# Running sums of the gates' logarithms in a gated linear attention: a prefix scan on VectorE in place of float32 triangular matmuls

**Profile.** One profiled execution on the slowest core, in us unless ns is written; L12 is line 12 of the kernel. 1 busy time (PEld: TensorE's weight loads), 2 busy tenths in 40 slices (PEclk: granted clock), 3 DMA queues, 4 the chain that ended last, 5 costly groups with the idle time before them and its releaser, 6 DMA issues. The chain is left out here.

```text
span 4452.6 us, 74044 instructions; the slowest of 8 cores (4413.6 to 4452.6 us)
## 1 busy us (share of the span) xinstructions
PE 4043.3 (91%) x24753; PEld 2222.0 (50%) x24753; DVE 1775.6 (40%) x3320; ACT 1876.5 (42%) x2751; POOL 991.8 (22%) x1087
## 2 busy tenths in 40 slices
PE   5999899999899998998999999959998899999994
PEld 2444443344444444544433344538567576586672
DVE  4666666642332213666666632342112111121134
ACT  3587788842331213677788832321111111111112
POOL 0132333333200000122333333241111111111201
PEclk8999999999999999999999999979999999999997
DMA  5000121132474341001121032527887777888887
GB/s 131 1 14 16 34 51 32 31 66 40 101 180 95 86 90 52 1 14 25 30 47 38 26 64 40 128 49 137 147 151 146 140 140 141 147 155 156 165 183 226
DMA packets 116476, 390.97 MB, mean 88 GB/s; under 512 B 19184, under 2 KB 30960, under 8 KB 97904
## 3 DMA queue, kind: packets, MB, share of 16 engines
q0 software_dynamic: 65008, 275.09, 34.8%
q1 hardware_dynamic: 51072, 110.65, 7.7%
HBM read 576.98 MB, written 49.61 MB: 141 GB/s over the span
## 5 line engine op out<-in xcount | busy, mean ns | idle before, releaser
L979 ACT ACTIVATE PT<-ps 128x1024 bf16<-128x1024 f32 x1024 | 1022.9, 1034 | 281.9 <-PE ps L767 281.7
L2191 PE MATMUL ps<-xgT,wgu_t 128*128 128x256 bf16 (+1 forms) x7168 | 850.1, 283 | 86.9 <-issue 59.3
L2191 PEld LDWEIGHTS ps<-xgT,wgu_t 128*128 128x128 bf16 x7168 | 709.2, 99 | 228.9 <-issue 93.2
L2262 ACT ACTIVATE sge<-ps 128x304 f32<-128x304 f32 x448 | 166.8, 421 | 751.8 <-PE ps L2191 710.6
L2213 PE MATMUL ps<-wdn_t,aT 128*128 128x512 bf16 x2016 | 443.4, 379 | 3.4 <-DVE yst L2303 3.4
L2327 DVE TENSOR_TENSOR aT<-ps,sge 128x304 bf16<-128x304 f32 x448 | 191.9, 469 | 631.8 <-PE ps L2191 611.0
L1553 PE MATMUL ps<-hT,wm_t 128*128 128x512 bf16 x1536 | 362.9, 379 | 0.0
L2213 PEld LDWEIGHTS ps<-wdn_t,aT 128*128 128x128 bf16 x2016 | 195.3, 98 | 233.0 <-issue 7.1
L1745 PE MATMUL ps<-hT,wf_t 128*128 128x512 bf16 x1408 | 304.7, 379 | 0.0
L1580 ACT ACTIVATE sg<-ps,vec 128x512 bf16<-128x512 f32 x192 | 131.7, 687 | 353.7 <-PE ps L1553 352.9
L1553 PEld LDWEIGHTS ps<-hT,wm_t 128*128 128x128 bf16 x1536 | 150.3, 98 | 181.3 <-issue 0.2
(11 more groups left out here) (296 smaller groups left out, 6395.5 us busy)
## 6 DMA issues: line engine op xcount, KB each, us to landing
wgu_t<-wE POOLq DMA_DIRECT2D x112, 1024.0 KB
wdn_t<-wEd POOLq DMA_DIRECT2D x112, 512.0 KB
wf_t<-wF POOLq DMA_DIRECT2D x22, 1024.0 KB, 9.0
ropeAt<-ropeA SPq DMA_DIRECT2D x40, 512.0 KB, 4.1
wm_t<-wM POOLq DMA_DIRECT2D x48, 384.0 KB, 4.8
xrb<-x SPq DMA_DIRECT2D x19, 512.0 KB, 5.7
xra<-x SPq DMA_DIRECT2D x16, 512.0 KB, 9.7
x<-xrb SPq DMA_DIRECT2D x16, 512.0 KB, 6.4
```

Of the source, the lines that this page charges most:

```text
L979: e.activation(out=t.PT[sl % 3][:], in_=src, func=AF.Exp, scale=scale).then_inc(s.ex.h, 1)
L2191: ins = e.matmul(ps[banks[2 * v + i]][:, 0:b - a], wv[:, v, c, k, :], t.xgT[:, k, a:b], start=(k == 0), stop=(k == 7))
L2262: e.activation(out=t.sge[n % 3][:, 0:HALF], in_=ps[GU_BANKS[ch % 2][i]][:, 0:HALF], func=AF.Silu).then_inc(s.es.h, 1)
```

**Timings so far.**

| what | value |
|---|---|
| median of 3 runs | 4453.44 us (4442.82 to 4489.15) |
| the profiled execution, its own time | 4454.21 us |
| span of the profiled core (slowest) | 4452.6 us |
| busy over the span: PE, PEld, DVE, ACT, POOL | 4043.3, 2222.0, 1775.6, 1876.5, 991.8 us |
| attention exponentials (PT<-ps, ACT), 1024 of them | 1022.9 us busy, 1034 ns each; idle before them 281.9 us, ended by PE |

**Task.**

```python
la_f = heads(log_sigmoid(c_af @ w_c_af_up + b_c_af) / 16, 4)   # log decay, forward
la_b = heads(log_sigmoid(c_ab @ w_c_ab_up + b_c_ab) / 16, 4)   # and backward
...
def gla_chunked(q, k, v, log_a):        # S_t = diag(a_t) S_(t-1) + k_t^T v_t, o_t = q_t S_t
    b = cumsum(log_a, axis=tokens of a chunk)     # inclusive
    q_t, k_t = q * exp(b), k * exp(-b)
    scores = where(causal, q_t @ k_t.T, 0)
    intra = scores @ v
    b_last = b[last token of the chunk]
    state = exp(b_last) * state + (k * exp(b_last - b)).T @ v
    inter = q_t @ (state entering the chunk)
    return intra + inter
oc = gla(q, k, v, la_f) + flip(gla(flip(q), flip(k), flip(v), flip(la_b)))
```

**Change tried.**

- The gate projection has its operands swapped, so that its output has features on the partitions and tokens on the columns; it is one matmul of 512 columns instead of four of 128.
- `gcu` moves from TensorE to VectorE: one `tensor_tensor_scan` over the softplus tile, now 4 chunks of 129 columns. Its step is state = (state + softplus) * keep, where `keep` is 0 in the first column of each chunk and 1 elsewhere, so the sum starts anew in every chunk.
- A new item `gcu_c` on VectorE subtracts from each chunk the value at column 64 (forward; for the backward direction the sum itself is subtracted from that value), and writes the softplus tile. It stands first in its slot.
- The two exponentials on ScalarE read this tile from SBUF instead of the sums in PSUM; `eg` has 516 columns instead of 512. The decay factors are taken from columns of `eb` and `eg`, and the memsets of their middle columns are left out.
- `gcu` no longer takes PSUM bank 5. The separate mask tensor, its load and its casts at the start are left out, and some tiles have other addresses.

```diff
@@ -83,11 +83,8 @@
     P[full, np.arange(128)] = 1.0
     c["permA"] = P
     s = np.arange(128)
-
-    f = (s[:, None] <= s[None, :]).astype(np.float32) - (s[:, None] <= 63)
-    b = (s[:, None] >= s[None, :]).astype(np.float32) - (s[:, None] >= 64)
-    f[:, 63], b[:, 64] = s <= 63, s >= 64
-    c["trif"], c["trib"] = f, b
+    c["trif"] = (s[:, None] <= s[None, :]).astype(np.float32)
+    c["trib"] = (s[:, None] >= s[None, :]).astype(np.float32)
     c["sut"] = (s[:, None] < s[None, :]).astype(np.float32)
     names = CONST_NAMES
     return np.ascontiguousarray(np.stack([c[n] for n in names], 1)), names
...
@@ -216,9 +211,9 @@
 
 
 
-SP, CU, TR, SC = 0, 1, 2, 3
+SP, TR, SC = 0, 1, 2
 SE, SL, EQ, EK = 0, 1, 2, 3
-DC, DD, MQ, QT, MK, KC, M1, M2 = range(8)
+CS, CX, DC, QT, DD, KC, M1, M2 = range(8)
 
 
 def make_sems(K, es, nc):
...
@@ -310,12 +304,17 @@
     t.kTc = at("kTc", [128, T], BF16, 110016)
     t.vtok = at("vtok", [128, NT, 128], BF16, 115136)
     t.oT = at("oT", [128, T], F32, 119232)
-    t.sp = at("sp", [128, 512], F32, 127424)
-    t.eb = at("eb", [128, 512], F32, 129472)
-    t.eg = at("eg", [128, 512], F32, 131520)
-    t.kt = at("kt", [128, 512], BF16, 133568)
-    t.qt = ring("qt", 2, [128, 512], BF16, 134592, 1024)
-    t.ktok = at("ktok", [128, 4, 128], BF16, 136640)
+
+
+
+    t.sp = at("sp", [128, 4, 129], F32, 127424)
+    t.cs = at("cs", [128, 4, 129], F32, 17024)
+    t.ends1 = at("ends1", [128, 4, 129], BF16, 19104)
+    t.eb = at("eb", [128, 4, 129], F32, 129504)
+    t.eg = at("eg", [128, 4, 129], F32, 131584)
+    t.kt = at("kt", [128, 512], BF16, 133664)
+    t.qt = ring("qt", 2, [128, 512], BF16, 134688, 1024)
+    t.ktok = at("ktok", [128, 4, 128], BF16, 136736)
     t.ms = ring("ms", 2, [128, 4, 128], BF16, 140736, 1024)
     t.Sst = ring("Sst", 2, [128, 128], F32, 142848, 512)
     t.Sbf = ring("Sbf", 2, [128, 128], BF16, 143872, 256)
@@ -524,6 +523,7 @@
             put(c + 1, "gsp_x", n + 1)
             put(c + 2, "gsp_l", n + 1)
             put(c + 3, "gcu", n + 1)
+            put(c + 4, "gcu_c", n + 1)
             put(c + 4, "gcu_q", n + 1)
             put(c + 5, "gcu_d", n + 1)
             put(c + 5, "gcu_k", n + 1)
@@ -565,7 +565,7 @@
             put(s + 5, "ya", p, 0)
             put(s + 5, "ya", p, 1)
 
-    rank = {"got": 0, "gst": 3, "rec": 2, "ev": 2}
+    rank = {"gcu_c": -1, "got": 0, "gst": 3, "rec": 2, "ev": 2}
     for s in table:
         table[s].sort(key=lambda it: rank.get(it[0], 0 if it[0].endswith("_e") else 1))
     return table
...
@@ -620,6 +620,11 @@
 
     h, k = n // 8, n % 8
     return (h, 0, k) if k < 4 else (h, 1, 7 - k)
+
+
+def columns(n):
+
+    return (slice(0, 128), 0, 128) if step_of(n)[1] else (slice(1, 129), 128, 0)
 
 
 def state_before(n, q):
@@ -848,19 +853,8 @@
             if n == 0:
                 e.wait_ge(s.gct.h, s.gct.at(4, l))
             take(5)
-            for q in range(4):
-                ins = e.matmul(ps[5][:, TT(q)], t.cT[:, TT(gi * 4 + q)], t.wup[:, d, :], start=True, stop=True)
-            ins.then_inc(s.gpe.h, 1)
+            e.matmul(ps[5][:], t.wup[:, d, :], t.cT[:, TB(gi)], start=True, stop=True).then_inc(s.gpe.h, 1)
             free[5] = (s.gac.h, s.gac.at(4 * n + SE, l))
-        elif kind == "gcu":
-            n = a[0]
-            d = step_of(n)[1]
-            take(5)
-            e.wait_ge(s.gac.h, s.gac.at(4 * n + SL, l))
-            for q in range(4):
-                ins = e.matmul(ps[5][:, TT(q)], t.sp[:, TT(q)], t.cst[:, 3 + d, :], start=True, stop=True)
-            ins.then_inc(s.gpe.h, 1)
-            free[5] = (s.gac.h, s.gac.at(4 * n + EK, l))
         elif kind == "gtr":
             n = a[0]
             take(5)
@@ -993,23 +987,25 @@
             e.activation(out=t.rsb[:], in_=t.rsb[:], func=AF.Exp, scale=-0.5).then_inc(s.aac.h, 1)
         elif kind == "gsp_x":
             n = a[0]
-            e.wait_ge(s.gpe.h, s.gpe.at(4 * n + SP, l))
-            e.activation(out=t.sp[:], in_=ps[5][:], func=AF.Exp, scale=-1.0).then_inc(s.gac.h, 1)
+            e.wait_ge(s.gpe.h, s.gpe.at(3 * n + SP, l))
+            if n:
+                e.wait_ge(s.gac.h, s.gac.at(4 * (n - 1) + EK, l))
+            e.activation(out=t.sp[:, :, 1:129], in_=ps[5].rearrange("p (j c) -> p j c", j=4), func=AF.Exp, scale=-1.0).then_inc(s.gac.h, 1)
         elif kind == "gsp_l":
             n = a[0]
             e.wait_ge(s.gac.h, s.gac.at(4 * n + SE, l))
-            e.activation(out=t.sp[:], in_=t.sp[:], func=AF.Ln, bias=ones, scale=1.0).then_inc(s.gac.h, 1)
+            e.activation(out=t.sp[:, :, 1:129], in_=t.sp[:, :, 1:129], func=AF.Ln, bias=ones, scale=1.0).then_inc(s.gac.h, 1)
         elif kind == "gcu_q":
             n = a[0]
-            e.wait_ge(s.gpe.h, s.gpe.at(4 * n + CU, l))
-            if n:
-                e.wait_ge(s.gdv.h, s.gdv.at(8 * (n - 1) + QT, l))
-            e.activation(out=t.eb[:], in_=ps[5][:], func=AF.Exp, scale=-1.0 / 16, bias=t.lnsc[:, 0:1]).then_inc(s.gac.h, 1)
+            own = columns(n)[0]
+            e.wait_ge(s.gdv.h, s.gdv.at(8 * n + CX, l))
+            e.activation(out=t.eb[:, :, own], in_=t.sp[:, :, own], func=AF.Exp, scale=-1.0 / 16, bias=t.lnsc[:, 0:1]).then_inc(s.gac.h, 1)
         elif kind == "gcu_k":
             n = a[0]
             if n:
                 e.wait_ge(s.gpo.h, s.gpo.at(n - 1, l))
-            e.activation(out=t.eg[:], in_=ps[5][:], func=AF.Exp, scale=1.0 / 16).then_inc(s.gac.h, 1)
+                e.wait_ge(s.gdv.h, s.gdv.at(8 * (n - 1) + DD, l))
+            e.activation(out=t.eg[:], in_=t.sp[:], func=AF.Exp, scale=1.0 / 16).then_inc(s.gac.h, 1)
         elif kind == "gf_e":
             h, gi, b = a
             i = final_index(h, gi)
@@ -1091,6 +1087,11 @@
             e.memset(t.ms[0][:], 0.0)
             e.memset(t.ms[1][:], 0.0)
             e.memset(t.ends[:], 1.0)
+            e.memset(t.sp[:], 0.0)
+            if l == 0:
+                e.wait_ge(s.ini.h, s.ini.at(1))
+                e.memset(t.ends1[:, :, 1:129], 1.0)
+                e.memset(t.ends1[:, :, 0:1], 0.0)
             e.memset(t.cT[:], 1.0).then_inc(s.gct.h, 1)
         elif kind == "gc_e":
             tb, b = a
@@ -1189,41 +1190,55 @@
                 elif h:
                     e.wait_ge(s.gdv.h, s.gdv.at(8 * (8 * h - 1 - gi) + QT, l))
                 e.tensor_copy(out=(t.qTc, t.kTc)[which][:, TB(gi)], in_=ps[b][:]).then_inc(s.gqk.h, 1)
+        elif kind == "gcu":
+            n = a[0]
+            e.wait_ge(s.gac.h, s.gac.at(4 * n + SL, l))
+            if n:
+                e.wait_ge(s.gdv.h, s.gdv.at(8 * (n - 1) + CX, l))
+            else:
+                e.wait_ge(s.gct.h, s.gct.at(0, l))
+            flat = [x[:].rearrange("p j c -> p (j c)") for x in (t.cs, t.sp, t.ends1)]
+            e.tensor_tensor_scan(flat[0], flat[1], flat[2], 0.0, ALU.add, ALU.mult).then_inc(s.gdv.h, 1)
+        elif kind == "gcu_c":
+            n = a[0]
+            d = step_of(n)[1]
+            e.wait_ge(s.gdv.h, s.gdv.at(8 * n + CS, l))
+            x = [t.cs[:], t.cs[:, :, 64:65].to_broadcast([128, 4, 129])]
+            e.tensor_tensor(out=t.sp[:], in0=x[d], in1=x[1 - d], op=ALU.subtract).then_inc(s.gdv.h, 1)
         elif kind == "gcu_d":
             n = a[0]
             h, d, gi = step_of(n)
-            mid, end, other = ((63, 127, 0), (64, 0, 2))[d]
-            tiles = t.eb[:].rearrange("p (j c) -> p j c", j=4)
+            own, end = columns(n)[:2]
             e.wait_ge(s.gac.h, s.gac.at(4 * n + EQ, l))
             if n >= 2:
                 e.wait_ge(s.gss.h, s.gss.at(4 * (n - 1) - 1, l))
 
-            e.tensor_copy(out=t.ends[:, d, 4 * gi + 1:4 * gi + 5], in_=tiles[:, :, end]).then_inc(s.gdv.h, 1)
-            e.wait_ge(s.gdv.h, s.gdv.at(8 * n + DC, l))
-            e.scalar_tensor_tensor(out=t.dec[:, d, 4 * gi:4 * gi + 4], in0=t.ends[:, d, 4 * gi + other:4 * gi + other + 4], scalar=128.0, in1=tiles[:, :, mid],
-                                   op0=ALU.mult, op1=ALU.mult).then_inc(s.gdv.h, 1)
-            e.wait_ge(s.gdv.h, s.gdv.at(8 * n + DD, l))
-            e.memset(tiles[:, :, mid:mid + 1], float(128.0 ** -0.5)).then_inc(s.gdv.h, 1)
-            e.wait_ge(s.gdv.h, s.gdv.at(8 * n + MQ, l))
+            e.tensor_copy(out=t.ends[:, d, 4 * gi + 1:4 * gi + 5], in_=t.eb[:, :, end]).then_inc(s.gdv.h, 1)
             e.wait_ge(s.gqk.h, s.gqk.at(h * 8 + gi * 2, l))
             if n >= 2:
                 e.wait_ge(s.gout.h, s.gout.at(n - 2, l))
-            e.tensor_tensor(out=t.qt[n % 2][:], in0=t.qTc[:, TB(gi)], in1=t.eb[:], op=ALU.mult).then_inc(s.gdv.h, 1)
+            out, x = [z.rearrange("p (j c) -> p j c", j=4) for z in (t.qt[n % 2][:], t.qTc[:, TB(gi)])]
+            e.tensor_tensor(out=out, in0=x, in1=t.eb[:, :, own], op=ALU.mult).then_inc(s.gdv.h, 1)
         elif kind == "gcu_t":
             n = a[0]
-            mid = (63, 64)[step_of(n)[1]]
+            h, d, gi = step_of(n)
+            start = columns(n)[2]
+            other = (0, 2)[d]
+
```

(39 more changed lines are left out.)

**Predicted.** In the mixer stretches the engines meet in every slot and none alone sets the pace. 4453 us - 32 for the removed matmuls + 4 for later VectorE = 4425 us, range 4395 to 4460 us.

**Effect.** The edit cost 2.0% of the run time.

The changed kernel takes 4549.16 us in the median (4528.99 to 4569.32), 1.0196 times the kernel before, 95% interval 1.0103 to 1.0288: about 87 us slower. (The two medians by themselves are 96 us apart; the means of the runs, 4461.8 and 4549.2, are 87 us apart.) The profiled execution took 4569.32 us, its span is 4567.7 us (slowest core).

What follows compares the result with a forecast made beforehand.

Steps and rivals of the forecast that it cites:

- the chain just fits: Each mixer step: 1.4 to 2.1 us of VectorE scan and subtraction fits beside ScalarE's two exponentials, 2.06 us, after the logarithm.
- strongest way to the slower side: VectorE reaches the scan late, ScalarE stands 0.7 us more a step; 45 us of stalls outweigh 32: 4466 us.
- gain of 32 us: Mixer steps: removing 64 float32 matmul groups, at most 61 us of TensorE, wins half a microsecond a step, 32 us.
- 4 us for a later VectorE: Mixer stretches: TensorE already waits 23.5 us a layer for VectorE's accumulator copy; later VectorE adds 4 us.
- bound on the scan: VectorE scan over 516 elements, without a profile row: bounded by one and two passes like the 0.69 us product, 0.7 to 1.4 us.

**Why the prediction was wrong.**

The main cause of the loss is one wait. In each of the 64 steps (32 a layer, each 4 chunks of one head and direction) ScalarE's exponential `eb`, which needs the running sums, came up in ScalarE's program order before VectorE had made them: ScalarE stood 70.2 us for them in all, against 13.7 us for the matmuls before, the attention exponentials behind it were late, and TensorE's wait for those rose from 52.7 to 163.5 us. The kernel before with a scan and a subtraction added whose result nobody awaited took 1.0002 times its old time (interval 0.9991 to 1.0013); with only the wait of `eb` added to that it took 1.0179 times (1.0157 to 1.0201), against 1.0196 (1.0103 to 1.0288) for the change itself. The changed kernel with `eb` and what follows it one slot later took 0.9972 times the time before (0.9954 to 0.9990).

- **The step that failed: "the chain just fits".** The prediction set the 2.06 us that ScalarE has from two attention exponentials against 1.4 to 2.1 us of scan and subtraction. Both durations were right: 1.02 us an exponential, 1.23 + 0.69 = 1.92 us for the two on VectorE. But the chain is more than its operations. VectorE does its work in order too, and reached the scan 0.98 us after the logarithm had ended and the subtraction 0.32 us after the scan; with 0.09 us of hand-over the chain took 3.32 us. ScalarE was ready for `eb` after 2.23 us on average (2.04 of work, 0.19 of other idle time), and 3.32 - 2.23 = 1.1 us is what it stood a step. The prediction put the new work mostly into VectorE's idle time, at a busy share of 50 to 65%. But idle time is not at hand when it is needed: of the 0.98 us before the scan VectorE itself was idle for 0.40, with items ahead of the scan that waited, mostly for a matmul of TensorE.
- **Named and ranked too low.** The prediction's strongest way to the slower side was this very mechanism, at 0.7 us more a step and 4466 us; slower by over 1% had 0.06. The wait grew by (70.2 - 13.7) / 64 = 0.9 us a step, and there was next to no gain to set it off against: the kernel lost 87 us for 56.5 us more of that wait. With the wait alone 58.7 us more of it made the mixer stretches 64.7 us longer. What is over after the change fits TensorE's lower clock, which the prediction did not have (at most 36 us, worked out below).
- **The gain of 32 us was mis-sized.** With the scan and subtraction cut to a few columns, so that `eb` waited only 7.6 us in all, the kernel was 0.9987 times the one before (0.9974 to 1.0000): about 6 us. With the full work and `eb` one slot later it was about 12. The prediction had itself counted 10.9 us of ScalarE in that half of a step, more than TensorE has there, and should have ended there: where ScalarE sets the pace, time taken from TensorE turns into waiting for ScalarE (101.3 us instead of 52.7 with the short scan).
- **The 4 us for a later VectorE were not there.** TensorE's wait for VectorE's copy of the accumulator was 46.7 us before and 44.8 us after, and 122 us of unawaited VectorE work had no price.
- **The bound on the scan held.** The prediction bounded it by 0.7 to 1.4 us from one and two passes; it took 1.23 us. Subtraction and scan over the same 516 columns took 693 and 1227 ns, 534 ns apart, 1.03 ns a column. The Trainium skill ("DVE: opcode table, instruction layouts, handler registers and perf-mode slots", section 6) says that the built-in scan runs at half throughput, and its page "VectorE: DVE Perf Modes" (section "The TRN2 errata — SBUF-src ops pay a fixed extra latency per instruction") gives (N + 151) / 0.96 ns for a float32 `tensor_tensor` add. By these pages an estimate for one pass is 695 ns, and for the scan with N doubled 1232 ns; the trace agrees with both.

**What stays open.** How much of the 87 us is the lower clock was not isolated; the traces bound it. By their records of the granted clock TensorE stood at 1.2 GHz for 121 us of the two mixer stretches after the change, 49 us before, 64 us with the wait alone and 49 us with `eb` one slot later. A microsecond at that level loses at most half a microsecond of work, so an estimate is at most (121 - 49) / 2 = 36 us of the 87.3 after the change, and at most 8 us of the 64.7 with the wait alone.

**What to carry to other kernels.**

When work moves from one engine to another, ask first where its result is awaited: count the time that the consumer has, in its own program order, against the whole chain on the new engine, with the in-order wait before each link and not only the durations. If it does not fit, move the consumer a slot later before judging the change; here this alone took the ratio from 1.0196 to 0.9972. Work that nobody waits for was free at 122 us, and one wait of 1.1 us a step cost 80 us; and 61 us of work taken from TensorE, which waits for ScalarE anyway, bought 6 to 12 us.

**What was not expected of the hardware.**

TensorE's granted clock fell after a standstill. Behind one of 2.90 us, for an attention exponential that `eb` had made late, the matmuls of 512 columns went on at 0.38 us and then, 1.4 us later, took 0.59 to 0.63 us, until about 533 us (timeline of the changed kernel):

```profile
528.36 0.38 PE L772 MATMUL ps<-qb,khB 128*128 128x512 bf16 x1
...
529.96 0.63 PE L772 MATMUL ps<-qb,khB 128*128 128x512 bf16 x1
...
530.38 0.63 PE L792 MATMUL ps<-PT,VbB 128*128 128x512 bf16 x1
...
533.93 0.38 PE L772 MATMUL ps<-qb,khB 128*128 128x512 bf16 x1
```

Stretches of the same time (from:to, length, busy us and instructions of PE, PEld, DVE, ACT, POOL, then granted clock, DMA share, GB/s):

```profile
528.00:532.00 4.00, 3.50 (x13) 1.49 (x14) 2.29 (x5) 3.37 (x4) 2.92 (x3) 0.64 0.00 0
532.00:536.00 4.00, 3.95 (x21) 1.77 (x20) 1.84 (x4) 1.51 (x2) 1.03 (x1) 0.93 0.15 16
536.00:540.00 4.00, 4.00 (x20) 1.78 (x19) 3.15 (x6) 2.62 (x3) 1.14 (x1) 1.00 0.00 0
```

The mean of 0.64 is a mixture of the two levels, 2.4 and 1.2 GHz. In the run where the matmuls stayed and only the wait was added, TensorE stood 1.97 us at the same step, and the matmuls behind it kept their 0.38 us. Over the two mixer stretches the granted clock was, before:

```profile
130.00:1070.00 940.00, 874.42 (x5121) 412.25 (x5122) 553.32 (x1060) 667.92 (x815) 286.29 (x277) 0.99 0.15 32
1760.00:2660.00 900.00, 831.19 (x4961) 393.32 (x4962) 554.44 (x1072) 657.23 (x801) 268.65 (x259) 0.99 0.14 30
```

and after:

```profile
130.00:1070.00 940.00, 809.40 (x4504) 362.98 (x4594) 588.57 (x1048) 661.44 (x801) 273.38 (x264) 0.97 0.15 30
1760.00:2660.00 900.00, 758.66 (x4267) 339.39 (x4348) 588.26 (x1050) 644.62 (x785) 240.81 (x231) 0.96 0.11 24
```

Core 4, on the other die, had the same 0.97 and 0.96. With the wait alone it was 0.99 and 0.98, and with `eb` one slot later 0.99 and 0.99. In the profiled executions the two mixer stretches were 87.3 us longer after the change and 64.7 us longer with the wait alone, though the change had taken 61 us of matmuls away. So the absence of the matmuls did not lower the clock by itself (the kernel with the exponential one slot later lacks them too). At the step compared, the standstill was 0.93 us longer without them, 2.90 us against 1.97 us, and the clock fell only behind the longer one. That this is how the whole difference in the clock arose is argued from that step and the totals, and no run isolates it.
